# TensorE multiplies constant matrices into an unused PSUM bank while it waits for the normed rows, the router and the routing

### Which function is being tuned?

```python
def rmsnorm(x, g):
    xf = x.astype(jnp.float32)
    y = xf * lax.rsqrt(jnp.mean(xf * xf, axis=-1, keepdims=True) + RMS_EPS)
    return (y * g.astype(jnp.float32)).astype(x.dtype)

def moe_swiglu(hn, w_router, w_gate_up, w_down):
    logits = jnp.einsum('bsd,de->bse', hn, w_router, preferred_element_type=jnp.float32)
    top_val, top_idx = lax.top_k(logits, TOP_K)
    top_w = jax.nn.softmax(top_val, axis=-1)
    gates = jnp.sum(jax.nn.one_hot(top_idx, N_EXPERTS, dtype=jnp.float32) * top_w[..., None], axis=-2)
    y = jnp.zeros_like(hn)
    for e in range(N_EXPERTS):
        y = y + gates[..., e:e + 1].astype(hn.dtype) * swiglu(hn, w_gate_up[e], w_down[e])
    return y

def reference(x, ...):
    h = x
    for i in range(DEPTH):                      # DEPTH = 2
        hn = rmsnorm(h, mix_norm[i])
        h = h + (dilated_mixer if i == 0 else stick_breaking_mixer)(hn, ...)
        hn = rmsnorm(h, ffn_norm[i])
        h = h + (swiglu if i == 0 else moe_swiglu)(hn, ...)
    return rmsnorm(h, final_norm)
```

### What does the change do?

A new helper issues `n` plain float32 matmuls of a matrix of ones by the identity, 128x128 each, into the first 128 columns of a bank that holds nothing of use at that point. Nobody reads the results, and no semaphore is set. It is called at six places: before the first transposes (20), before the waits for `h` of the second and third norm (20 each) and of the fourth (30), between the router's sums and the wait for the chosen experts (12), and after the first gather (5).

```diff
+            def keep_warm(n, b):
+
+                for _ in range(n):
+                    matmul(bank[b][:, 0:P], ones[:, :], ident[:, :], start=True, stop=True)
+
...
             nc.tensor.sem_inc(s_free, SPLIT)
             pe.wait_ge(s_const, 2)
+            keep_warm(20, 5)
             transpose_x()
...
                 out_part(ch, 1, 1, banks, x_hi, x_lo)


+            keep_warm(20, 5)
             pe.wait_ge(s_h, 4)
             transpose_x()
             for j in range(GU_CHUNKS):
...
+            keep_warm(20, 5)
             pe.wait_ge(s_h, 8)
             transpose_x()
...
             out_part(1, 1, 1, banks, y_hi, y_lo)


+            keep_warm(30, 6)
             pe.wait_ge(s_h, 12)
             transpose_x()
             pe.wait_ge(s_rtlo, 1)
...
                 ins = matmul(bank[6][:, t * NE:(t + 1) * NE], lgT[:, t * P:(t + 1) * P], fold[:, :], start=True,
                              stop=True)
             ins.then_inc(s_lg, 1)
+            keep_warm(12, 7)

             pe.wait_ge(s_took, 1)
             took = r["took"]
...
             gather()
+            keep_warm(5, 4)
             pe.wait_ge(s_routed, 1)
             turns = pe.value_load(turns_i[0:1, 0:1], min_val=NE, max_val=2 * NE)
```

### What does the profiler show before the change?

How to read it: one execution, slowest core, us unless ns; L and a number is a source line. 1 busy time by engine, 2 the same in 40 slices (tenths; PEclk the granted TensorE clock), 3 DMA queues, 4 the chain that set the end, 5 groups by cost and what they waited for, 6 DMA issues and landing times.

```text
span 1788.8 us, 25803 instructions
## 1 busy us (share of the span) xinstructions
PE 1731.9 (97%) x9766; PEld 1487.7 (83%) x9766; DVE 1271.3 (71%) x1096; ACT 1070.1 (60%) x1037; POOL 48.1 (3%) x87
## 2 busy tenths in 40 slices
PE   7999999899999899789999999999999999999997
PEld 7999998699998888578888888888888888888885
DVE  5444454554444544579899899898998998998997
ACT  4444443444443455457677777677777776776775
POOL 1000000001100011100000000000000000000000
PEclk9999999999999999999999999999999999999999
DMA  9533432255555433269999999999999999999992
GB/s 333 184 119 120 136 122 95 71 180 186 189 187 190 142 130 118 72 199 354 342 348 362 349 348 370 341 348 378 332 348 364 348 356 354 348 364 347 348 373 106
DMA packets 384398, 460.73 MB, mean 258 GB/s; under 512 B 7105, under 2 KB 314305, under 8 KB 384337
## 3 DMA queue, kind: packets, MB, share of 16 engines
q1 hardware_dynamic: 383584, 457.21, 77.1%
q0 software_dynamic: 752, 2.65, 0.4%
HBM read 458.78 MB, written 1.05 MB: 257 GB/s over the span
## 4 chain that ended last, share of the span: by engine, by line
PE 95%; DVE 3%; ACT 1%; issue 1%; DMA 1%; DVEq 0%; SPq 0%; ACTq 0%
PE bank L1132 92%; PE bank L1501 1%; PE bank L1268 1%; ACT w_hi L473 1%; DMA raw<-in_dil_w_in 1%; DVE hn L788 0%; PE bank L1233 0%; DVE w_lo L744 0%; ACT hn L480 0%; DVE newton L765 0%; DVE a_s L852 0%; DVE nmax L857 0%; ACT a_s L531 0%; DVE x_lo L796 0%; ACT a_pT L541 0%
## 5 line engine op out<-in xcount | busy, mean ns | idle before, releaser
L744 DVE TENSOR_TENSOR w_lo<-raw,w_hi 128x2048 fp32r<-128x2048 f32 x436 | 998.3, 2292 | 314.1 <-ACT w_hi L473 298.9
L473 ACT ACTIVATE w_hi<-raw 128x2048 fp32r<-128x2048 f32 x436 | 835.4, 1916 | 212.1 <-PE bank L1132 207.9
L1132 PE MATMUL bank<-w_hi,g_hi 128*128 128x512 f32 x896 | 356.3, 398 | 1.5 <-DVE g_lo L1025 1.5
L1132 PE MATMUL bank<-w_lo,g_hi 128*128 128x512 f32 x896 | 352.6, 394 | 0.0
L1132 PE MATMUL bank<-w_hi,g_lo 128*128 128x512 f32 x896 | 350.7, 391 | 0.0
L1132 PE MATMUL bank<-x_hi,w_hi 128*128 128x256 f32 x960 | 275.3, 287 | 1.6 <-DVE x_lo L796 1.6
L1132 PE MATMUL bank<-x_hi,w_lo 128*128 128x256 f32 x960 | 272.6, 284 | 0.0
L1132 PE MATMUL bank<-x_lo,w_hi 128*128 128x256 f32 x960 | 272.5, 284 | 0.0
L1132 PEld LDWEIGHTS bank<-w_hi,g_lo 128*128 128x128 f32 x896 | 168.6, 188 | 35.2
L1132 PEld LDWEIGHTS bank<-w_lo,g_hi 128*128 128x128 f32 x896 | 168.3, 188 | 35.4
L1132 PEld LDWEIGHTS bank<-w_hi,g_hi 128*128 128x128 f32 x896 | 168.3, 188 | 35.4 <-issue 1.7
(11 more groups left out here) (180 smaller groups left out, 1692.3 us busy)
## 6 DMA issues: line engine op xcount, KB each, us to landing
raw<-in_moe_w_gate_up SPq DMA_DIRECT2D x224, 1024.0 KB, 7.4
raw<-in_moe_w_down SPq DMA_DIRECT2D x112, 1024.0 KB, 7.3
raw<-in_dil_w_in SPq DMA_DIRECT2D x36, 1024.0 KB, 4.9
raw<-in_ffn_w_gate_up SPq DMA_DIRECT2D x28, 1024.0 KB, 5.3
raw<-in_ffn_w_down SPq DMA_DIRECT2D x14, 1024.0 KB, 5.0
raw<-in_sb_w_qkv SPq DMA_DIRECT2D x12, 1024.0 KB, 5.1
raw<-in_dil_w_out SPq DMA_DIRECT2D x4, 1024.0 KB, 4.9
raw<-in_sb_w_out SPq DMA_DIRECT2D x4, 1024.0 KB, 5.0
```

The source lines that it names most:

```text
L473: nc.scalar.activation(w_hi[:, b], raw[:, a], ACT.Copy).then_inc(s_hi, c[s_hi].step())
L744: nc.vector.tensor_tensor(w_lo[:, b], raw[:, a], w_hi[:, b].bitcast(F32), ALU.subtract).then_inc(s_split, c[s_split].step())
L1132: return nc.tensor.matmul(*a, **k)
```

### How long did it take before?

| what | value |
|---|---|
| time, median of 3 runs | 1789.68 us (1789.64 to 1789.9) |
| profiled execution, its own time | 1790.88 us |
| its span | 1788.8 us |
| TensorE (PE) busy | 1731.9 us, 97% |
| TensorE weight load (PEld) busy | 1487.7 us, 83% |
| VectorE (DVE) busy | 1271.3 us, 71% |
| ScalarE (ACT) busy | 1070.1 us, 60% |
| chain that ended last | PE 95%, DVE 3%, ACT 1%, issue 1%, DMA 1% |
| mean granted clock of TensorE | 0.99 |

### Did it help?

New time over old: 0.998, so close to no change.

The changed kernel takes 1787.68 us, median of 18 runs (1785.16 to 1789.0), beside 1790.95 us for the kernel before in the same comparison (18 runs, 1789.24 to 1794.43). The ratio is 0.998, 95% interval 0.9974 to 0.9987, so about 3.6 us faster (0.2% of 1791; the medians differ by 3.3 us). The profiled execution took 1787.65 us with a span of 1785.7 us, 3.1 us under the span before.

What follows compares the result with a forecast made beforehand. TensorE, 97% busy, was taken to bound the kernel. Routing and norm terms summed to 5.7 us, of which a bit more than half, 3.3 us, was expected, giving 1786.4 us, between 1784.2 and 1788.6.

Steps and rivals of the forecast that it cites:

- The routing can give 1.6 us in the gather and 1.1 us in the rank matmuls: In the routing: the first gather, 5.35 us, takes 3.73 at full clock, saving 1.6; ten rank matmuls before it save 1.1.
- The second and third norm give 0.8 us each: Behind these norms' waits: products at full clock save 0.5 us, the last four transposes 0.3 us, 0.8 us per norm.
- The first norm gives up to 1.4 us, but TensorE idles again before its first products: At the first norm: the same saving over 3 us of half clock, up to 1.4 us, doubted because TensorE idles again.
- The fourth norm gives nothing: At the fourth norm: the wait is 4.7 us longer than the filling and VectorE sets the pace behind, so no gain.
- Twenty fillers take 2.4 us, thirty 3.5 us: In the norm waits: added matmuls take 0.12 us each at full clock, less than the 5.45 and 8.21 us waits.
- The clock is held in a bit more than half of 5.7 us: Over all places: 3.3 us of the 5.7 us is gained, as remaining idle stretches and sparse transposes may drop the clock.
- What is won ahead of the expert loop stays: In the expert loop: TensorE is on the chain there, so gains won ahead of it stay.
- The strongest way to be slower, fillers that move a drop of the clock into dense products: Fillers also hold back the first transposes: some 2 us lost, 1791.7 us; chance 0.02 for slower by over 0.2%.

### Why the prediction came out right, and where its steps missed

The main cause of the gain: in three places that lie on the chain TensorE now runs at 2.4 GHz instead of 1.2 GHz. The first products and transposes of the third norm give 1.26 us, the rank matmuls 1.02 us (2.64 to 1.62 us), and the first gather 1.52 us (6.43 to 4.91 us with the eviction behind it), 3.8 us in all. These are from the first trace of the changed kernel; its second gives 1.29, 1.01 and 1.52 us. The measured gain is 3.6 us by the ratio 0.998 and 3.3 us by the medians (1790.95 to 1787.68); 3.3 us was forecast. The time forecast, 1786.4 us, was 1.3 us too low, because it started from 1789.68 us for the kernel before, which took 1790.95 us in the comparison. The mean granted clock was 0.994 to 0.998 in all 29 timed executions of the changed kernel on record and 0.985 to 0.990 in all 54 of the kernel before that have it.

The traces of kernels with parts of the change bear the cause out place by place; of their times, only that of the last is clear of no gain. With the fillers of the routing alone the ratio was 0.9994 in each of two comparisons (0.9985 to 1.0003 and 0.9984 to 1.0003), and both traces show the rank matmuls at full clock and the gather mostly at half (5.46 and 5.47 us). With those of the norms alone the ratio was 0.9991 (0.9981 to 1.0); the third norm was again 1.26 us shorter, and the gather ran at half clock even longer (6.55 us). With the routing's fillers and four more ahead of the gather the gather took 3.84 us, and the ratio was 0.9988 (0.9979 to 0.9997), a gain of 2.1 us.

Step by step:

- *The routing can give 1.6 us in the gather and 1.1 us in the rank matmuls.* Right in size: 1.52 and 1.02 us. The rank's 1.1 us doesn't follow from the figures given for it, as ten records at 0.25 us against 0.12 us would give 1.3 us; their pitch in the traces, 0.217 us before and 0.115 after, gives the 1.0 us measured. They are ten records of five matmuls. What the step did not see is that the two are won separately. The rank matmuls had the full clock in all seven traces other than that of the kernel before, even in the one without the routing's fillers. The kernel before was traced only once, so it is not shown that they are at half clock in each of its executions. The gather had it in the two traces of the changed kernel and in the one with still more fillers at the norms, but lost it in both traces with the routing's fillers alone and in the one with the norms' fillers alone. With the routing's fillers alone it was held once the 1.15 us of waiting ahead of the gather was filled too.
- *The second and third norm give 0.8 us each.* Mis-sized both ways. The third gave 1.26 to 1.29 us in every trace with fillers ahead of it: there VectorE delivers a group of rows every 0.69 us (2.74 us for four), where at the second norm it takes 1.07 us (4.30 for four), and four transposes at half clock need 0.85 us, so at the third norm all sixteen held up the chain and not the last four alone. From the first transpose to the first product it took 3.30 us before and 2.59 us after, 0.7 us of the gain; the products at full clock give the other 0.55. The second lost 0.23 us in one trace of the changed kernel and gained 0.60 us in the other: the clock fell among the transposes in the first and not in the second. With the routing's fillers alone, and none ahead of this norm, one trace shows the same loss (247.44 us beside 247.20), so the 0.23 us need not come from the fillers.
- *The first norm gives up to 1.4 us, but TensorE idles again before its first products.* The doubt was right. From the start to the second norm two traces of the changed kernel show nothing (348.86 and 348.76 us beside 348.82). The kernel with the norms' fillers alone, the same there, shows 1.24 us, and one with no fillers there 1.19 us. The gain comes and goes without them.
- *The fourth norm gives nothing.* It costs 0.17 and 0.16 us (18.47 and 18.46 us beside 18.30). Before, the clock came back during the transposes; with the fillers it fell later, in the middle of them, and came back later, among the router's products.
- *Twenty fillers take 2.4 us, thirty 3.5 us.* Wrong by a factor of two: 4.62 and 6.86 us. The step divided the gather's 3.73 us by its 32 records, and took a record for a matmul of the program; the gather has 16. A plain float32 matmul of 128 columns takes 4.62 / 20 = 0.23 us at full clock. The Trainium skill, page "FP8 and Floating Point Precision", section "TensorE Precision Notes", says that true float32 makes four passes through the array. By that page an estimate is 4 x 128 columns at 2.4 GHz, 0.21 us, and the 0.23 us measured agrees. The miss did no harm at the second and fourth norm, since the waits were longer still (5.45 and 8.21 us): 0.99 and 1.54 us stayed idle, where the prediction saw 3 and 4.7 us. At the first norm the 20 fillers began at half clock, took 6.65 us and held the transposes back by 1.2 us (from 10.46 to 11.62 us). The transposes then took 1.91 us instead of 3.65, so the first products were not late (15.59 us beside 15.71).
- *The clock is held in a bit more than half of 5.7 us.* Near, and partly by luck: 3.6 us came out. The share was a guess, for the places that hold the clock change between executions of one kernel, and one trace could not tell them. Its misses also cancelled: the third norm gave 0.5 us more than its term, while the first gave nothing in either trace of the changed kernel and the second nothing in one of them. The Trainium skill, page "TensorE: Matmul & The Clock Gate", section "What's actually happening", says of the start of a kernel that the number of matmuls at the low clock differs between runs of the same kernel. The traces here agree: between 16 and 19 us two kernels that are the same up to there, neither with a filler ahead, ran 16 products in one trace and 27 in the other.
- *What is won ahead of the expert loop stays.* Right: the changed kernel is 3.36 us ahead when the loop begins and 3.43 us at its last scatter.
- *The strongest way to be slower, fillers that move a drop of the clock into dense products.* What there is of it is small: 0.17 and 0.16 us at the fourth norm, and perhaps the 0.23 us at the second in one trace. In the last scatter, far behind every filler, the clock fell in both traces of the changed kernel and not in that of the kernel before, and the stage was 0.33 and 0.07 us longer; that the fillers cause it is not shown.

What stays open: why the gather keeps the full clock in the changed kernel and not with the routing's fillers alone. The norms' fillers move the moments at which the clock changes; that this is the reason was not tried. How often the kernel before loses the clock at each place is not known from its one trace either. Nor is it shown that filling the gaps of the transposes as well makes the kernel faster: one trace had the full clock behind all four norms and in the routing, and a span of 1783.2 us, but the times (ratio 0.9982) don't differ from the change without it (0.9979).

### What carries over to other kernels?

A kernel that is 97% busy on TensorE can still run at half clock behind each wait on a norm or a routing; price it as the work at half clock on the chain, by comparing the same instructions at either clock elsewhere in the trace, and not by the wait. Filling the wait doesn't settle the stretch behind it. With the routing's fillers alone, filling the 1.15 us of waiting left ahead of the gather made the gather 1.6 us shorter (5.46 to 3.84 us); in the changed kernel the same 1.15 us stayed unfilled and the gather took 3.84 us all the same. Fillers can also outlast the wait: begun at half clock, 20 of them took 6.65 us and not 4.62. Where the moments of the clock's changes wander from run to run, one trace tells which places can gain, and only many timed runs or several traces tell how much they do.

### What did the runs show of the hardware?

- The granted clock in the records is 1.00 from the start of a trace to the first recorded change, also where the counts show half clock (16 products in 3 us beside 27).
- The clock can fall inside dense work: in the two traces of the kernel with the routing's fillers alone it fell 1.0 and 0.7 us into the gather and cost 1.6 us (5.46 and 5.47 against 3.84). TensorE had been busy without a break since the gather began, with 1.15 us of waiting ahead of that and the five narrow rank matmuls before.
- Where the clock falls and returns differs between traces of the same instructions: the stage of the second norm took 247.43 us in one trace of the changed kernel, with the clock at half for 3.4 us, and 246.60 us in the other, with the clock at 1.00 throughout.
- A plain float32 matmul of 128 columns shows as two records of 0.116 us at full clock (4.62 / 40).
